# A 104-row rope product in the maximum pass, and the MLP's scale and shift one stage later

## The chip, the cores and the metric

The kernel runs as one program on the 8 cores of a Trainium2 chip (two dies of four cores); every core computes 128 latent and 16 context tokens and keeps all the latent keys. The time of a run is that of its slowest core, in device microseconds. Before the change: median 338.05 us of 3 runs (337.47 to 339.17).

## The reference

One layer of a diffusion transformer for 1024 latent and 128 context tokens, width 1024, float32:

- `mod = silu(c) @ w_ada + b_ada`, six sections of 1024: shift, scale, gate for attention, the same for the MLP, for two conditioning vectors (latent, context).
- `h = rmsnorm(x) * (1 + scale1) + shift1`, then one projection into q (256), compressed kv (128), a rope key (32) and the pooling input u (512).
- Multi-head latent attention with 8 heads: a score is `q_nope . k_nope + q_rope . k_rope`, the first part computed here against the 128-wide compressed keys (w_k is absorbed into q: `qc`), the second 32 wide (`qr`, `krT`). Softmax over 1024 latent + 128 cached context keys; context tokens read only context.
- A pooling mixer, the output projection `w_o`, gated residual; then `h2 = rmsnorm(x) * (1 + scale2) + shift2`, a squared-ReLU MLP (4096), gated residual and a last rmsnorm.

Outputs are the tokens of both kinds and the context's new keys.

## The kernel before

The order of work is one list, STEPS, written out by hand. Each engine walks through it and executes the functions that it has under a step's name, so one list sets the order of TensorE, VectorE, ScalarE and GpSimd alike. SyncE issues all DMAs in an order of its own (from L283 on).

**The modulation.** ADA_ORDER is scale1, shift1, scale2, shift2: sections 0 to 3 of `rows`. A section has 8 weight blocks of 128 x 1024. `rows(s, i)` (L891) multiplies block i of section s with the two silu vectors: four 256-column products side by side on 32 columns of the array each. `rows_out(s)` copies the two banks to SBUF (first half ScalarE L480, second VectorE L621), `cols_a(s)` and `cols(s)` (L912) turn the rows into columns by 8 tiny products, and VectorE writes `mod` (L627). Each section uses banks 0 and 1. The gates' sections are instead multiplied on VectorE (`gate`, L646): two products of 128 x 1024 for each of 8 blocks.

**The ring.** All these blocks, w_o, w1 and w2 stream through a ring of 8 slots of 512 KB, in the order of `stream`: ada 0 to 3, gate 0, w_o, w1 and w2. SyncE issues block n once block n - 8 has been used. Ahead of the first gate block it also waits for q's products and loads silu spread over all partitions.

**The stage ahead of attention.** q_a, q_sum, turn(0) (transposes of keys), then rows(2, 0..7), q_wide, turn(1), cols(2), q_b (L1008), turn(2), u (L1028, the pooling input, into banks 0 and 1), absorb (L1019), u.

**The maximum pass.** `top(h)` (L1063, L1064) computes for head h the 128 x 1152 scores in a cheap form, to find each query's maximum: three thirds of 384 keys, each a product of `qc_hi` (stationary, 128 rows) and one of `qr[0:32]` (stationary, 32 rows), fp32r. VectorE reduces them (L782) out of three banks; there are two sets of banks, and head h + 2 waits for the reduction of head h. rows(3, 0..5) stand after heads 0 to 5. Then top_c (the context's maximum) and top_t (transposes); VectorE writes the negated maxima into rows 96 to 103 of `qr` (L793, L795). rows(3, 6) and (3, 7) follow on TensorE.

`qr` and `krT` have 104 rows (STACK): 32 high parts, 32 high parts again or corrections, 32 low parts, and 8 rows for the maxima. Until top_t these 8 rows of `qr` are zero and those of `krT` one (memsets at the start, rows_set).

**The attention loop.** 18 half steps `lat(i)`, i.e. 9 key tiles by 2 groups of four heads: four products of 512 columns into one bank (L1082 to L1085, the last on all 104 rows), ScalarE's exponential (L550), and the products with the values two steps behind (L1090). GpSimd and VectorE add up the exponentials (L421, L806). BESIDE lists what stands beside a step: ctx and rows_out(3) at 1, cols(3) at 2, gate(0, 0..7) at 3 to 10, mix (the pooling mixer's product) at 12. After the loop: first w_o products (L1150), which wait for mix's copies (L754), sums, values, the other w_o products.

**The MLP** goes from some 202 us to 332 us and is not touched.

Of the kernel before, what the change touches and what calls it, by code (L numbers as in the profile page):

```python
# [14 lines left out]
F32, F32R = mybir.dt.float32, mybir.dt.float32r  # L15
# [13 lines left out]
H, NOPE, ROPE, VD = 8, 64, 32, 64  # L29
# [11 lines left out]
LKEY = LAT + PAST  # L41
# [23 lines left out]
for _i in range(4):  # L65
# [1 line left out]
STEPS += [("rows_out", 1), ("sq", 4), ("roots", (0, 4)), ("kv", 4), ("cols_a", 1), ("cols", 1), ("sq", 5), ("stat", 4), ("warm", 2), ("shift", 0), ("kv", 5), ("wide", 0), ("stat", 5),  # L67
          ("roots", (4, 6)), ("sq", 6), ("shift_out", 0), ("h", 0), ("norm", 0), ("kv", 6), ("sq", 7), ("kv", 7), ("stat", 6), ("sq", 8), ("kv", 8), ("unit", 0),
          ("norm", 1), ("q_a", 0), ("stat", 7), ("stat", 8), ("roots", (6, 9)), ("unit", 1), ("q_sum", 0), ("turn", 0), ("q_diag", 0), ("norm", 2)]
STEPS += [("rows", (2, i)) for i in range(DC)]  # L70
STEPS += [("q_wide", 0), ("rows_out", 2), ("turn", 1), ("unit", 2), ("cols_a", 2), ("cols", 2), ("q_b", 0), ("turn", 2), ("u", (0, 0)), ("u", (0, 1)), ("absorb", 0), ("u", (1, 0)), ("u", (1, 1))]

HALVES = 2 * (LKEY // P)
BESIDE_TOP = {h: [("rows", (3, h))] for h in range(6)}
BESIDE = {1: [("ctx", 0), ("rows_out", 3)], 2: [("cols_a", 3), ("cols", 3)], 12: [("mix", 0), ("mix", 1)]}
for _i in range(DC):
    BESIDE[3 + _i] = BESIDE.get(3 + _i, []) + [("gate", (0, _i))]
for _i in range(H):
# [21 lines left out]
def program(nc, a, ctx):  # L100
    def sb(name, shape, dt=F32):
        return ctx.enter_context(nc.sbuf_tensor(name, shape, dt))
# [72 lines left out]
    qc = [sb(f"qc_{i}", [P, H, N], F32R) for i in ("hi", "lo")]  # L175
    qr = sb("qr", [STACK, H, N], F32R)

    qc_ctx, qr_ctx = sb("qc_ctx", [P, H * COWN], F32R), sb("qr_ctx", [ROPE, H * COWN], F32R)
    mask, inv_count = sb("mask", [P, HW]), sb("inv_count", [P, G, HW])
    top, top_c = sb("top", [P, H]), sb("top_c", [P, 1])  # L180
    r2 = sb("r2", [P, 2, 2])
# [93 lines left out]
    with nc.Block() as block:  # L275

        @block.sync
        def _(sp):
            def weights(n):
                if n >= RING:  # L280
                    sp.wait_ge(*used(n - RING))
                kind, i, j = stream[n]
                sp.dma_start(ring[:, n % RING, :], source[kind](i, j)).then_inc(ring_in[n % RING], 16)  # L283

            def tile(t):
                sp.dma_start(x[:, t, :, :], a["x"][t]).then_inc(x_in[t], 16)

            sp.dma_start(cols[:, :], a["cols"]).then_inc(cols_in, 16)
            sp.dma_start(ident[:, :], a["ident"]).then_inc(ident_in, 16)
            for n in range(DC):  # L290
                weights(n)
            sp.dma_start(w_kv[:, :, :], a["w_kv"]).then_inc(w_kv_in, 16)
            for i in range(4):
                tile(TILES[i])
                if i == 0:

                    sp.wait_ge(silu_rows_set, 1)
                    sp.dma_start(a["silu"].rearrange("j c n -> c j n"), silu_rows).then_inc(silu_kept, 16)
                weights(DC + 2 * i)
                weights(DC + 2 * i + 1)  # L300
            tile(TILES[4])
            tile(TILES[5])
            sp.dma_start(rope_k[:, :, :, :], a["rope_k"]).then_inc(tabs_in, 16)
            sp.dma_start(kv_gain[:, :], a["kv_gain"]).then_inc(tabs_in, 16)
            sp.dma_start(keys[:, CACHE_T, :], a["cache_ckv"]).then_inc(tabs_in, 16)
            sp.dma_start(kr[:, CACHE_T, :, :], a["cache_krope"].unsqueeze(1).to_broadcast([PAST, 3, ROPE])).then_inc(tabs_in, 16)
            sp.dma_start(w_q, a["w_q"]).then_inc(w_q_in, 16)
            for t in TILES[6:]:
                tile(t)
            sp.dma_start(w_qb[:, :, :], a["w_qb"]).then_inc(w_qb_in, 16)  # L310
            sp.dma_start(rope_q[:, :, :], a["rope_q"]).then_inc(w_qb_in, 16)
            sp.dma_start(w_k[:, :, :], a["w_k"]).then_inc(w_qb_in, 16)
            for n in range(2 * DC, 3 * DC):
                weights(n)
            sp.dma_start(w_u, a["w_u"]).then_inc(w_u_in, 16)
            sp.dma_start(mask[:, :], a["mask"]).then_inc(w_u_in, 16)
            sp.dma_start(inv_count[:, :, :], a["inv_count"]).then_inc(w_u_in, 16)
            sp.dma_start(w_pool[:, :], a["w_pool"]).then_inc(w_u_in, 16)
            sp.dma_start(w_v[:, :], a["w_v"]).then_inc(w_v_in, 16)
            for n in range(3 * DC, len(stream)):  # L320
                if n == place["gate", 0, 0]:

                    sp.wait_ge(silu_kept, 16)
                    sp.wait_ge(qc_filled, 4)
                    sp.wait_ge(rope_lo, 1)
                    for j in range(2):
                        sp.dma_start(silu_wide[j], a["silu"][j].rearrange("c n -> (c n)").unsqueeze(0).to_broadcast([P, D])).then_inc(silu_wide_in, 16)
                weights(n)
                if n == place["w1", 0, 0]:

                    sp.wait_ge(keys_set, XT)
                    sp.dma_start(a["new_ckv"], keys[:, CTX_T, :]).then_inc(stored, 16)
                    sp.wait_ge(kr_set, 2 * XT)
                    sp.dma_start(a["new_krope"], kr[:, CTX_T, 0, :]).then_inc(stored, 16)
# [248 lines left out]
        def _(dve):  # L583
# [147 lines left out]
            def absorb(_):  # L731
                for i, (b, h) in enumerate(ABSORB):
                    dve.wait_ge(qc_hi, i + 1)
                    nc.vector.tensor_tensor(qc[1][:, h:h + 3:2, :], bank[b][:, 0:2 * N].rearrange("p (m n) -> p m n", m=2),
                                            qc[0][:, h:h + 3:2, :].bitcast(F32), ALU.subtract).then_inc(qc_lo, 1)

                dve.wait_ge(qr_set, 12)
                nc.vector.tensor_copy(qr_ctx[:, :].rearrange("p (h n) -> p h n", h=H), qr[0:ROPE, :, OWN:N].bitcast(F32)).then_inc(ctx_put, 1)

            def pool_in(at):  # L740
                r, i = at
# [132 lines left out]
        def _(pe):  # L874
            mm = nc.tensor.matmul

            def rows(at):

                s, i = at
                if at == (0, 0):  # L880
                    pe.wait_ge(silu_set, 2)
                if s and i == 0:

                    pe.wait_ge(mod_set, s)
                    if s == 3:
                        pe.wait_ge(u_set, 2)
                quarter, half = divmod(i, 2)
                w = block_in(pe, "ada", s, i)
                out = bank[quarter // 2][:, quarter % 2 * 256:(quarter % 2 + 1) * 256]
                for j in range(4):  # L890
                    op = mm(out[32 * j:32 * j + 32, :], silu[:, 4 * half + j, :], w[:, j * 256:(j + 1) * 256], start=half == 0, stop=half == 1,  # L891
                            skip_group_check=True)
                op.then_inc(ring_used, 1)
# [128 lines left out]
            def pool_in(at):  # L1022
                r, i = at
                pe.wait_ge(w_u_in, 64)
                pe.wait_ge(mod_set, 3)
                g = 2 * r + i
                for c in range(DC):
                    op = mm(bank[pool_bank[r]][:, i * HW:(i + 1) * HW], w_u[:, c, g * P:(g + 1) * P], h_own[:, c, :], start=c == 0, stop=c == DC - 1)  # L1028
                op.then_inc(u_filled, 1)
# [23 lines left out]
            def tops(h):  # L1053

                if h == 0:
                    pe.wait_ge(qc_lo, 4)
                    pe.wait_ge(qr_set, 12)
                    pe.wait_ge(t_lo, len(TURNS))
                if h >= 2:
                    pe.wait_ge(top_set, h - 1)  # L1060
                for i in range(3):
                    out, cut = bank[2 + 3 * (h % 2) + i][:, 0:third], slice(i * third, (i + 1) * third)
                    mm(out, qc[0][:, h, 0:OWN], keysT[0][:, cut], start=True, stop=False)  # L1063
                    op = mm(out, qr[0:ROPE, h, 0:OWN], krT[0:ROPE, cut], start=False, stop=True)  # L1064
                op.then_inc(m_filled, 1)

            def top_ctx(_):
                pe.wait_ge(top_set, H - 1)
                pe.wait_ge(ctx_put, 2)
                mm(bank[2][:, 0:P], qc_ctx[:, :], keysT[0][:, LKEY:KEYS], start=True, stop=False)  # L1070
                mm(bank[2][:, 0:P], qr_ctx[:, :], krT[0:ROPE, LKEY:KEYS], start=False, stop=True).then_inc(m_filled, 1)
                warm(5, 4)

            def top_rows(_):
# [219 lines left out]
```

## Time and profile before

| | |
|---|---|
| runs | 338.05 us median (337.47 to 339.17) |
| the profiled execution's own time | 339.57 us |
| its span, slowest core (core 7) | 337.8 us |
| spans of the other cores | 330.4 to 335.5 us |
| TensorE busy | 319.4 us (95%) |
| VectorE / ScalarE / GpSimd busy | 141.7 / 58.7 / 48.9 us |
| DMA | 76.51 MB, mean 227 GB/s |

The span is the time from the first to the last instruction on a core; the time of a run has 1.8 us beside it. The end of a matrix product is modelled, so that neighbouring products overlap in the rows: the distance between two starts says what one takes. The granted clock is 1.00 at 2.4 GHz and 0.50 at 1.2 GHz.

### The profile page before, as it was taken

The numbers are of one execution on the slowest core, as the hardware profiler recorded it, in microseconds if no ns is written. First come the engines' busy times: TensorE is split into PE (matmuls) and PEld (weight loads), VectorE is DVE, ScalarE is ACT, GpSimd is POOL, SyncE is SP. The second block draws the span as 40 slices with busy tenths as digits, with TensorE's granted clock in tenths as the row PEclk, the third lists the DMA queues.
The fourth block names the chain that finished last, engine by engine and source line by source line (L and its number), as shares of the span: only waits on it lengthen the run. The fifth ranks groups of instructions, "written<-read, shape, count | busy, mean of one in ns | idle before, by whom it ended". The sixth has DMA issues, their size and how long they took to land.

```text
span 337.8 us, 5477 instructions; the slowest of 8 cores (330.4 to 337.8 us)
## 1 busy us (share of the span) xinstructions
PE 319.4 (95%) x2264; PEld 270.4 (80%) x2264; DVE 141.7 (42%) x283; ACT 58.7 (17%) x146; POOL 48.9 (14%) x80
## 2 busy tenths in 40 slices
PE   5898999979999999999969999999999999999993
PEld 4477899948964346766649989999999999999992
DVE  3009438764543324399975342233033123300033
ACT  1011325333700000332310201000000000001023
POOL 0003020353044000134550230000000000000000
PEclk9599999959995555999989999999999999999996
DMA  6999999999743230343525364999999999998201
GB/s 148 315 320 353 326 308 332 345 319 336 273 160 115 89 123 6 120 124 124 169 83 149 111 245 144 316 299 327 336 296 301 330 321 294 319 334 286 90 3 70
DMA packets 22337, 76.51 MB, mean 227 GB/s; under 512 B 3096, under 2 KB 4392, under 8 KB 21928
## 3 DMA queue, kind: packets, MB, share of 16 engines
q1 hardware_dynamic: 22312, 76.16, 68.9%
q8 instruction: 18, 0.29, 0.3%
q14 instruction: 7, 0.06, 0.1%
HBM read 75.47 MB, written 0.68 MB: 225 GB/s over the span
## 4 chain that ended last, share of the span: by engine, by line
issue 44%; PE 41%; DVE 9%; DMA 3%; ACT 1%; SPq 0%; POOL 0%; POOLq 0%; DVEq 0%; ACTq 0%
PE bank L891 6%; PE bank L899 5%; PE bank L1064 4%; PE bank L1063 4%; DVE w_qu_then_tokens L646 4%; PE bank L945 4%; DMA ring<-in_w_ada 3%; PE bank L1150 3%; PE bank L1028 3%; PE bank L1160 2%; PE bank L912 2%; PE bank L1008 1%; DVE wg_kv_then_sums L660 1%; DVE sq_then_pool L588 1%; PE bank L1042 1%
## 5 line engine op out<-in xcount | busy, mean ns | idle before, releaser
L1188 PE MATMUL bank<-w_qu_then_tokens,ring 128*128 128x144 f32 x512 | 68.1, 286 | 0.7 <-POOL w_qu_then_tokens L462 0.4
L1188 PEld LDWEIGHTS bank<-w_qu_then_tokens,ring 128*128 128x128 f32 x512 | 64.8, 190 | 1.0 <-POOL w_qu_then_tokens L462 0.6
L1150 PE MATMUL bank<-wg_kv_then_sums,ring 128*128 128x144 f32 x480 | 63.7, 286 | 0.0
L1150 PEld LDWEIGHTS bank<-wg_kv_then_sums,ring 128*128 128x128 f32 x480 | 60.8, 190 | 0.0
L863 DVE TENSOR_TENSOR wg_kv_then_sums<-sq_then_pool 128x144 f32<-128x144 f32 x32 | 9.9, 308 | 92.0 <-ACT sq_then_pool L576 83.2
L576 ACT ACTIVATE sq_then_pool<-bank 128x144 f32<-128x144 f32 x32 | 9.3, 290 | 117.7 <-PE bank L1188 117.7
L891 PE MATMUL bank<-ring,silu 128*32 128x256 f32 x256 | 24.5, 503 | 3.5 <-DMA ring<-in_w_ada 3.5
L899 PE MATMUL bank<-ones 128*128 128x128 f32 x142 | 25.0, 330 | 1.4 <-POOL q_r L428 1.4
L899 PEld LDWEIGHTS bank<-ones 128*128 128x128 f32 x142 | 21.5, 232 | 5.6 <-issue 4.1
L646 DVE SCALAR_TENSOR_TENSOR w_qu_then_tokens<-ring,w_qb_then_gain 128x1024 f32<-128x1024 f32 x16 | 24.6, 1535 | 0.6
L945 PE MATMUL bank<-wg_kv_then_sums,x_then_p 128*128 128x160 f32 x144 | 21.4, 302 | 1.4 <-DVE wg_kv_then_sums L660 1.4
L550 ACT ACTIVATE x_then_p<-bank 128x512 f32<-128x512 f32 x18 | 10.8, 597 | 64.8 <-PE bank L1085 64.7
L945 PEld LDWEIGHTS bank<-wg_kv_then_sums,x_then_p 128*128 128x128 f32 x144 | 19.9, 190 | 1.9 <-DVE wg_kv_then_sums L660 1.7
L646 DVE SCALAR_TENSOR_TENSOR w_qu_then_tokens<-ring,w_kv_then_q 128x1024 f32<-128x1024 f32 x16 | 20.4, 1278 | 0.1
L782 DVE TENSOR_REDUCE top<-bank 128x1 f32<-128x1152 f32 x8 | 10.9, 1357 | 22.8 <-PE bank L1064 22.8
L345 POOL TENSOR_TENSOR r<-r,minus_half 128x2 f32<-128x2 f32 x2 | 1.4, 709 | 130.0 <-DVE r L771 130.0
L588 DVE TENSOR_REDUCE sq_then_pool<-sq_then_pool 128x128 f32<-128x1024 f32 x9 | 17.3, 1941 | 6.1 <-ACT sq_then_pool L470 6.1
L1090 PE MATMUL bank<-x_then_p,keys 128*128 128x512 f32 x36 | 18.1, 591 | 0.0
L891 PEld LDWEIGHTS bank<-ring,silu 128*32 128x32 f32 x256 | 7.5, 131 | 12.1 <-issue 8.7
L1064 PE MATMUL bank<-krT,qr 32*128 32x384 f32 x24 | 15.4, 642 | 0.0
L1063 PE MATMUL bank<-keysT_hi,qc_hi 128*128 128x384 f32 x24 | 15.3, 638 | 0.0
L1063 PEld LDWEIGHTS bank<-keysT_hi,qc_hi 128*128 128x128 f32 x24 | 6.4, 267 | 9.6 <-issue 9.6
(167 smaller groups left out, 364.0 us busy)
## 6 DMA issues: line engine op xcount, KB each, us to landing
ring<-in_w SPq DMA_DIRECT2D x64, 512.0 KB, 5.4
ring<-in_w_ada SPq DMA_DIRECT2D x32, 512.0 KB, 15.6
ring<-in_w_gate SPq DMA_DIRECT2D x16, 512.0 KB, 4.7
x_then_p<-in_x SPq DMA_DIRECT2D x9, 512.0 KB, 17.6
ring<-in_w_o SPq DMA_DIRECT2D x8, 512.0 KB, 3.6
w_qu_then_tokens<-in_w_u SPq DMA_DIRECT2D x1, 2048.0 KB, 20.2
w_qu_then_tokens<-in_w_q SPq DMA_DIRECT2D x1, 1024.0 KB, 17.0
w_qb_then_gain<-in_w_qb SPq DMA_DIRECT2D x1, 1024.0 KB, 12.8
```

Source lines behind the costliest of these rows:

```text
L550: nc.scalar.activation(pT[:, k, half * 512:(half + 1) * 512], bank[2 + i % 3], ACT.Exp, scale=SCALE).then_inc(p_set, 1)
L588: nc.vector.tensor_reduce(ssq[:, i % 2, :], sq[:, i % 2, :, :].rearrange("p c n -> p n c"), AX_X, ALU.add).then_inc(x_added, 1)
L646: op = nc.vector.scalar_tensor_tensor(products, w, 1.0, silu_wide[j], ALU.mult, ALU.mult, accum_out=gate_sum[:, i, d, j:j + 1])
L782: nc.vector.tensor_reduce(top[:, h:h + 1], banks[:, b:b + 3, 0:LKEY // 3], AX_XY, ALU.max).then_inc(top_set, 1)
L891: op = mm(out[32 * j:32 * j + 32, :], silu[:, 4 * half + j, :], w[:, j * 256:(j + 1) * 256], start=half == 0, stop=half == 1, skip_group_c ...
L899: mm(bank[b][:, 0:P], ones[:, :], ones[:, :], start=True, stop=True)
L945: op = mm(kv_out(i), x[:, t, c, :], wg_kv[:, kind_of(t), c, :], start=c == 0, stop=c == DC - 1, skip_group_check=True)
L1063: mm(out, qc[0][:, h, 0:OWN], keysT[0][:, cut], start=True, stop=False)
L1064: op = mm(out, qr[0:ROPE, h, 0:OWN], krT[0:ROPE, cut], start=False, stop=True)
L1090: mm(bank[5 + half], keys[:, k, :], pT[:, k, half * 512:(half + 1) * 512], start=k == 0, stop=k == LKEY // P - 1).then_inc(pv_done, 1)
L1150: op = mm(acc(i, d), w[:, d * P:(d + 1) * P], moving, start=first and any(held[0] == d for _, held in ACC[i]), stop=False, skip_group_chec ...
L1188: op = mm(bank[HIDDEN[f % 4]][:, 0:N], w[:, c * P:(c + 1) * P], h2[:, c, :], start=c == 0, stop=c == DC - 1)
```

## The change

The maximum pass multiplies all 104 rows of `qr` with all of `krT`, not the first 32; `qr_ctx` gets 104 rows and the waits for the two memsets. Section 2 (scale2) is multiplied in the maximum pass, all eight blocks, where section 3 had six; its copies are ahead of top_c, its columns beside step 0 of the attention loop. Section 3 (shift2) goes in pairs of blocks beside steps 2 to 5, its rows_out beside step 6, its columns beside step 7. SyncE issues section 2's blocks after w_v and not ahead of w_u, and u waits for two sections, not three.

```diff
-STEPS += [("rows", (2, i)) for i in range(DC)]
-STEPS += [("q_wide", 0), ("rows_out", 2), ("turn", 1), ("unit", 2), ("cols_a", 2), ("cols", 2), ("q_b", 0), ("turn", 2), ("u", (0, 0)), ("u", (0, 1)), ("absorb", 0), ("u", (1, 0)), ("u", (1, 1))]
+STEPS += [("q_wide", 0), ("turn", 1), ("unit", 2), ("q_b", 0), ("turn", 2), ("u", (0, 0)), ("u", (0, 1)), ("absorb", 0), ("u", (1, 0)), ("u", (1, 1))]
...
-BESIDE_TOP = {h: [("rows", (3, h))] for h in range(6)}
-BESIDE = {1: [("ctx", 0), ("rows_out", 3)], 2: [("cols_a", 3), ("cols", 3)], 12: [("mix", 0), ("mix", 1)]}
+BESIDE_TOP = {h: [("rows", (2, h))] for h in range(H)}
+BESIDE = {0: [("cols_a", 2), ("cols", 2)], 1: [("ctx", 0)], 6: [("rows_out", 3)], 7: [("cols_a", 3), ("cols", 3)], 12: [("mix", 0), ("mix", 1)]}
+for _i in range(4):
+    BESIDE[2 + _i] = BESIDE.get(2 + _i, []) + [("rows", (3, 2 * _i)), ("rows", (3, 2 * _i + 1))]
...
-STEPS += [("top_c", 0), ("top_t", 0), ("rows", (3, 6)), ("rows", (3, 7))]
+STEPS += [("rows_out", 2), ("top_c", 0), ("top_t", 0)]
...
-            for n in range(2 * DC, 3 * DC):
-                weights(n)
...
-            for n in range(3 * DC, len(stream)):
+            for n in range(2 * DC, len(stream)):
...
+                dve.wait_ge(rows_set, 2)
-                nc.vector.tensor_copy(... qr[0:ROPE, :, OWN:N] ...)
+                nc.vector.tensor_copy(... qr[:, :, OWN:N] ...)
...
-                    if s == 3:
+                    if s == 2:
                         pe.wait_ge(u_set, 2)
...
-                    op = mm(out, qr[0:ROPE, h, 0:OWN], krT[0:ROPE, cut], start=False, stop=True)
+                    op = mm(out, qr[:, h, 0:OWN], krT[:, cut], start=False, stop=True)
```

## Rows read from the trace of the kernel before

**Rows 1.** The page: granted TensorE clock in 40 slices of 8.4 us, tenths.
```profile
PEclk9599999959995555999989999999999999999996
```
**Rows 2.** The cores: span in us, mean granted clock.
```profile
core 0: 330.6 us, clock 0.932
...
core 7: 337.8 us, clock 0.911
```
**Rows 3.** Windows, core 7: stretch, length, busy time by engine, PEclk, DMA share, GB/s.
```profile
96.10:129.11 33.01, 33.01 (x98) 13.93 (x97) 10.03 (x8) 0.00 (x0) 8.26 (x15) 0.56 0.29 97
134.39:170.55 36.16, 36.16 (x142) 23.98 (x138) 29.83 (x38) 12.18 (x22) 13.92 (x8) 1.00 0.42 132
```
**Rows 4.** Timeline, TensorE, maximum pass: start us, us, engine, line, tiles, shapes, count.
```profile
98.33 0.64 PE L891 MATMUL bank<-ring,silu 128*32 128x256 f32 x8
98.90 0.44 PE L1063 MATMUL bank<-keysT_hi,qc_hi 128*128 128x384 f32 x1
99.27 0.43 PE L1064 MATMUL bank<-krT,qr 32*128 32x384 f32 x1
```
**Rows 5.** Timeline, TensorE, later in the same pass.
```profile
106.57 1.08 PE L891 MATMUL bank<-ring,silu 128*32 128x256 f32 x8
107.58 0.69 PE L1063 MATMUL bank<-keysT_hi,qc_hi 128*128 128x384 f32 x1
108.20 0.68 PE L1064 MATMUL bank<-krT,qr 32*128 32x384 f32 x1
```
**Rows 6.** Timeline, TensorE, scores of the attention loop.
```profile
135.19 0.40 PE L1085 MATMUL bank<-qr,krT 104*128 104x512 f32 x1
135.43 0.39 PE L1082 MATMUL bank<-qc_hi,keysT_hi 128*128 128x512 f32 x1
```
**Rows 7.** Timeline, weight loads (PEld): one of the pass, one of the scores.
```profile
99.27 0.18 PEld L1064 LDWEIGHTS bank<-krT,qr 32*128 32x128 f32 x1 [0.18 <-issue]
...
135.19 0.19 PEld L1082 LDWEIGHTS bank<-qc_hi,keysT_hi 128*128 128x128 f32 x1
```
**Rows 8.** Timeline, TensorE, the stage ahead of the pass.
```profile
69.46 1.22 PE L992 MATMUL bank<-ones,q_sq 128*128 128x2 f32 x8 [2.46 <-ACT q_sq L520]
...
72.08 5.59 PE L891 MATMUL bank<-ring,silu 128*32 128x256 f32 x64
...
80.53 4.17 PE L1008 MATMUL bank<-qn,w_qb_then_gain 128*128 128x144 f32 x32
```
**Rows 9.** Timeline, VectorE, the same stage.
```profile
74.24 0.43 DVE L710 TENSOR_SCALAR diag<-ident,q_r 128x128 f32<-128x128 f32 x2
74.70 0.97 DVE L675 SCALAR_TENSOR_TENSOR kv<-bank,r_tok,shift_kv 128x160 f32<-128x160 f32 x3
```
**Rows 10.** Timeline, TensorE of core 4: q_b in a half-clock spell.
```profile
76.62 5.84 PE L1008 MATMUL bank<-qn,w_qb_then_gain 128*128 128x144 f32 x32
```
**Rows 11.** Timeline: VectorE and TensorE from the last reduction to the attention loop.
```profile
129.22 1.36 DVE L782 TENSOR_REDUCE top<-bank 128x1 f32<-128x1152 f32 x1 [2.34 <-PE bank L1064]
...
132.89 1.28 DVE L793 SCALAR_TENSOR_TENSOR qr<-bank,ident 8x512 fp32r<-8x512 f32 x2 [2.11 <-PE bank L1077]
...
134.39 0.50 PE L1082 MATMUL bank<-qc_hi,keysT_hi 128*128 128x512 f32 x1
```
**Rows 12.** Timeline: first gate product, end of the gates, first w_o products.
```profile
140.56 1.21 DVE L646 SCALAR_TENSOR_TENSOR w_qu_then_tokens<-ring,w_kv_then_q 128x1024 f32<-128x1024 f32 x1
...
171.22 0.17 DVE L652 TENSOR_TENSOR mod<-gate_sum,cols 128x16 f32<-128x16 f32 x1
...
173.65 5.86 PE L1150 MATMUL bank<-w_qu_then_tokens,ring 128*128 128x144 f32 x32 [3.10 <-DVE w_qu_then_tokens L754]
```
**Rows 13.** Timeline, TensorE, attention loop: the columns of one section.
```profile
138.59 1.84 PE L912 MATMUL bank<-pick,mod_rows 128*128 128x2 f32 x16
```
**Rows 14.** The page's DMA issues: KB each, median us to landing.
```profile
ring<-in_w_gate SPq DMA_DIRECT2D x16, 512.0 KB, 4.7
...
ring<-in_w_o SPq DMA_DIRECT2D x8, 512.0 KB, 3.6
```

More of the change, by code:

```diff
@@ L176, in program @@
     qr = sb("qr", [STACK, H, N], F32R)
-    qc_ctx, qr_ctx = sb("qc_ctx", [P, H * COWN], F32R), sb("qr_ctx", [ROPE, H * COWN], F32R)
+    qc_ctx, qr_ctx = sb("qc_ctx", [P, H * COWN], F32R), sb("qr_ctx", [STACK, H * COWN], F32R)
     mask, inv_count = sb("mask", [P, HW]), sb("inv_count", [P, G, HW])
@@ L737, in absorb @@
                 dve.wait_ge(qr_set, 12)
-                nc.vector.tensor_copy(qr_ctx[:, :].rearrange("p (h n) -> p h n", h=H), qr[0:ROPE, :, OWN:N].bitcast(F32)).then_inc(ctx_put, 1)
+                dve.wait_ge(rows_set, 2)
+                nc.vector.tensor_copy(qr_ctx[:, :].rearrange("p (h n) -> p h n", h=H), qr[:, :, OWN:N].bitcast(F32)).then_inc(ctx_put, 1)
             def pool_in(at):
@@ L1024, in pool_in @@
                 pe.wait_ge(w_u_in, 64)
-                pe.wait_ge(mod_set, 3)
+                pe.wait_ge(mod_set, 2)
                 g = 2 * r + i
@@ L1058, in tops @@
                     pe.wait_ge(t_lo, len(TURNS))
+                    pe.wait_ge(rows_set, 2)
                 if h >= 2:
@@ L1070, in top_ctx @@
                 mm(bank[2][:, 0:P], qc_ctx[:, :], keysT[0][:, LKEY:KEYS], start=True, stop=False)
-                mm(bank[2][:, 0:P], qr_ctx[:, :], krT[0:ROPE, LKEY:KEYS], start=False, stop=True).then_inc(m_filled, 1)
+                mm(bank[2][:, 0:P], qr_ctx[:, :], krT[:, LKEY:KEYS], start=False, stop=True).then_inc(m_filled, 1)
                 warm(5, 4)
```

## The prediction

> **What bounds the kernel now.** I read the page's slices first, then the cores, then the TensorE timeline of the slow stretch. The slices show TensorE nearly always busy and the granted clock at 5 tenths (1.2 of 2.4 GHz) in slices 13 to 16 [rows 1]; the cores differ by their clock, the slowest being core 7 with 337.8 us against 330.6 on core 0 [rows 2]. The windows put a name to the slow stretch: the maximum pass takes 33.01 us at a mean clock of 0.56, the attention loop after it 36.16 us at 1.00 [rows 3]. The chain of waits runs through TensorE there, so this pass sets the end.
>
> Inside the pass TensorE is "busy" yet slow. At the full clock a product of 384 columns comes every 0.37 us (98.90 to 99.27) [rows 4]. In the scores of the attention loop, also fp32r, 512 columns take 0.24 us (135.19 to 135.43) [rows 6]. The weight loads say why: in the maximum pass each load begins only with its own product, after idle load time (99.27, 0.18 idle); in the scores it begins while the product ahead still streams (load at 135.19, back to back) [rows 7]. The one difference in kind is that the maximum pass alternates 128-row and 32-row stationaries, the scores 128-row and 104-row ones. At the half clock the same product comes every 0.62 us (107.58 to 108.20) and a weight block of "rows" takes 1.01 [rows 5].
>
> **Part 1, the early stage: rows(2) and cols(2) leave it.** Before, TensorE starts q_sum at 69.46, rows(2) at 72.08 for 5.59, q_b at 80.53 [rows 8]. Without them q_b waits for VectorE: krT's correction, then diag at 74.24 for 0.43, then three kv rows 74.70 + 0.97 = 75.67 [rows 9], then the qn product (about 0.45), so q_b starts near 76.2: 4.3 us earlier. What the removed work covered is now idle, and this costs clock. Core 7 was at half clock here already, for most of slice 9, 67.6 to 76.0 [rows 1]; core 4 shows what a q_b in a half-clock spell costs, 5.84 us where core 7 took 4.17 [rows 8, 10]. With only transposes and tiny products between 72 and 76 I expect q_b to start at half clock on every core. The price lies between 0 and about 3.2 us (half of a 6.4 us spell, as core 7's was by 1 us windows, 69.6 to 76); nearest is core 4's 1.7, and I take 2.3, since the spell starts nothing busy. The gain is 4.3 - 2.3 = 2.0. turn(2) is ready near 80.6 by the same VectorE chain and q_b ends near 82.5, so no second wait. The pass starts at 96.1 - 2.0 = 94.1. Of the DMAs, the eight rows(2) blocks now stand behind w_u, the tables and w_v on SP's queue; those arrive earlier, and the blocks themselves are wanted 20 us later, so this costs 0. The eight rows(3) blocks then wait for ring slots freed in the pass, and are wanted from the third attention step on: 0.
>
> **Part 2, the maximum pass.** 48 products. With the load under the stream, a product lasts its 384 columns, 384/512 of 0.233 = 0.175, and I take 0.18; the ends are 0.16 and 0.233 (a 512-column product). That makes 8.6 us (7.7 to 11.2). Eight rows(2) blocks between heads at 0.57 (98.33 to 98.90 [rows 4]) make 4.6. Sum 13.2, 1.65 per head; VectorE's reduction of 1.36 per head [rows 11] with two sets of banks stays just below that, so TensorE still sets the pace, but with only 0.3 to spare. The two added waits (rows_set) are for memsets at the kernel's start, 0, and qr_ctx's copy has 128 columns either way. The clock: a mean of 0.56 over 33.01 [rows 3] is 4.0 us at full clock and 29.0 at half, so it fell 4 us into the pass, and what preceded the fall is a stream in which 384 columns occupy under half of each 0.37 us, half of it on 32 rows. The new stream is as dense as the scores that held 1.00 [rows 3], so I expect 1.00.
>
> The Trainium skill, "TensorE: Matmul & The Clock Gate", speaks against this part twice: in LDWEIGHTS it says that a 32x128 load takes as long as a 128x128 one, and in Part 3 that a load overlaps a running product only when their row groups differ, which 104 and 128 rows don't do. By it a product would stay at 0.37 and the pass at 22 us or more. The first sentence agrees with the trace (0.18 and 0.19 [rows 7]); the second does not, as the scores' loads overlap on shared rows.
>
> After the pass: VectorE ends the eighth reduction 0.8 after the last block (it runs beside it), copies mod_rows (0.69, newly here, ahead of top_c), reduces top_c (0.28); transposes 0.4; the first half of 132.89's 1.28 [rows 11]. That is about 3.0 us at full clock against 5.28 (129.11 to 134.39). Attention starts at 94.1 + 13.2 + 3.0 = 110.3, where it was 134.39: 24.1 earlier.
>
> **Part 3, the attention loop gets longer.** TensorE gains eight rows(3) blocks (4.6 at 0.57, about 4.0 back to back) and one more cols section (1.84 with its modelled end, some 1.7 [rows 13]); it ran 36.16, so about 42. VectorE is the other bound. Its gate products went from 140.56 (6.2 into the loop) to 171.22, then an addition and mix, and TensorE waited 3.10 for it to 173.65 [rows 12]. A gate block needs the ring slot of a rows(3) block, and these are now multiplied after step 2: lat 0 and cols end 2.6 into the loop, step 1 and ctx 4.0, step 2 5.9, first block 6.4, then 3.6 to 4.7 to land [rows 14], so the first gate product starts near 10.2 instead of 6.2. Then 29.5 us of gates and additions, 0.8 for rows_out(3) and cols(3), 2.5 for the last addition and mix: 43. And cols(3), asked for on TensorE about 20 into the loop, needs VectorE's rows_out(3), which stands behind three gate products and comes near 21 to 22: TensorE waits 1 to 2, ending at 43 to 44. I take 43.8 where it was 39.26: +4.5. If VectorE had no such queue this would be 42, and if the gates land with 4.7 each and every second one is slow (2.28 instead of 1.22, as beside GpSimd now), 48.
>
> **Part 4, the rest.** From 173.65 to 337.8 nothing is changed: 164.15. Core 7 loses 1.7 in it, as 3.10 us idle [rows 12] were followed by half clock (the 8 in slice 21 [rows 1]); this may go, and a like spell may appear after the sparse stretch around cols(3). Between -1.5 and +2; I take 0.
>
> Sum: 110.3 + 43.8 + 164.15 = 318.2 us of span, 19.6 less than 337.8. The profiled execution's time was 339.57, so 320.0; the median of the runs lies 1.5 below that one, 338.05, so I forecast **318.5**. The same sum on core 0 gives 313, so the slowest core still sets the time through its early clock.
>
> **Rivals.** (a) The load hides, the clock falls anyway. Rows blocks and VectorE's near-tie thin the stream; what speaks for it is that all cores shown fell here. 48 x 0.34 (384 columns at 1.2 GHz plus 0.02) + 8 x 1.01 = 24.4 instead of 13.2, and 1.5 in the tail: 331. (b) The load does not hide although the clock holds (the skill's rule): 48 x 0.37 + 4.6 = 22.4, +9.2: 328. Against it: rows 6 and 7. (c) Slower than before: neither load nor clock changes, because the exposed load has another cause than row height (qc as stationary, 384 columns). The pass stays 33.0 + 2 blocks of 1.01 and a tail of 4.5, 1.2 more than 38.3; the early stage gives 2.0, the attention loop takes 4.5: +3.7, 342. It decides from products at 0.58 us or more. (d) The attention loop is bound by late gates, 48 us: 322.7.
>
> **How the numbers follow.** Forecast 0.68 (own range 313.5 to 322), (a) 0.13, (b) 0.05, (c) 0.04, (d) 0.10. The range 312 to 329 takes in the bounds of the likeliest case (-2.3 early, -1.5 late, -0.9 products; +2.6 products, +2 late), (d) and (b); (a) lies mostly outside. A measurement here tells 0.5% (1.7 us) from no change. Faster by more 0.95, within 0.01, slower 0.04.
>
> **What would show it.** Part 1: q_b starting 3.5 us or more earlier in the chain, at granted clock 0.50. Part 2: products 0.16 to 0.23 us apart, loads back to back, granted clock 1.00 through the pass, its length near 13. Part 3: first gate product near 10 us into the loop, a TensorE wait ahead of the second half of cols(3), loop to first w_o product near 44. Wrong if products stay over 0.3 us apart, if the clock falls in the pass, or if VectorE's reduction sets the pace (over 1.8 per head).

## The result, and the profile after

The changed kernel takes 343.42 us (median of 4 runs, 342.46 to 344.10), where the kernel before takes 337.76 in the runs beside it: a ratio of 1.0175, 95% interval 1.0114 to 1.0236. It is slower by 1.1 to 2.4%; I had forecast 318.5 us, 6% faster, and a range of 312 to 329. The profiled execution took 343.96 us; core 2 is the slowest, with a span of 342.2. The ratios here and below leave out executions in which the cores of one die ran longer at a lower clock than those of the other.

First the page's slices, of TensorE's busy tenths and of its granted clock, to be held against [rows 1].

```profile
PE   7889999769999999999999999999999999999993
...
PEclk9999989958888678778888888888999999999995
```

The stretch at 5 tenths in slices 13 to 16 is gone, as I had said. In its place the clock reads 6 to 8 from slice 10 to slice 28, nearly half of the kernel. The cores say that this is no single core's bad luck (span in us, mean granted clock; before, [rows 2], no core was below 0.911):

```profile
core 0: 340.6 us, clock 0.884
...
core 2: 342.2 us, clock 0.871
...
core 7: 339.3 us, clock 0.878
```

What the clock is there, the windows of core 2 show (columns as in [rows 3]; in the counts of TensorE an fp32 product stands twice, an fp32r one once):

```profile
73.00:74.00 1.00, 1.00 (x6) 0.99 (x6) 0.91 (x3) 0.82 (x5) 0.00 (x0) 0.50 1.10 340
...
79.00:80.00 1.00, 1.00 (x11) 1.00 (x10) 0.02 (x1) 0.53 (x2) 0.00 (x0) 1.00 0.00 0
...
81.00:82.00 1.00, 1.00 (x9) 1.00 (x8) 0.96 (x3) 0.00 (x0) 0.00 (x0) 0.81 0.00 0
...
242.00:243.00 1.00, 1.00 (x10) 1.00 (x10) 0.15 (x1) 0.00 (x0) 0.00 (x0) 1.00 1.18 373
...
94.53:114.02 19.49, 18.71 (x128) 12.17 (x128) 12.91 (x13) 0.60 (x1) 8.31 (x15) 0.81 0.64 192
...
204.00:236.00 32.00, 32.00 (x219) 32.00 (x218) 6.88 (x15) 1.75 (x6) 0.00 (x0) 0.81 0.79 249
244.00:300.00 56.00, 56.00 (x460) 56.00 (x458) 16.45 (x35) 4.08 (x14) 0.00 (x0) 1.00 0.97 311
```

Half clock in the spell ahead of q_b, a moment of full clock, and then 0.81 of 2.4 GHz (1.95 GHz) from 80.5 to 241.6 us: through u, the maximum pass, the attention loop, w_o and the first third of the MLP, broken only by two spells at half clock in the attention loop (116.0 to 122.8 and 143.3 to 146.7). Then 1.00 again, in the middle of an MLP whose work does not change. All eight cores show it, from between 78.4 and 81.6 us until between 240.1 and 242.8. I call it **the hold** below. The kernel before, in its profile, does the same MLP work at full clock, 263 rows of products in the 32 us in which the held core does 219 (core 7 of before, same window):

```profile
204.00:236.00 32.00, 32.00 (x263) 32.00 (x262) 9.34 (x20) 2.61 (x9) 0.00 (x0) 1.00 0.86 281
```

Now the pass, in the TensorE timeline of core 2 (columns as in [rows 4]); it answers to [rows 4, 5, 8, 12, 13].

```profile
67.72 0.80 PE L992 MATMUL bank<-ones,q_sq 128*128 128x2 f32 x8 [2.47 <-ACT q_sq L519]
...
72.57 0.85 PE L997 MATMUL bank<-diag,ones 128*128 128x144 f32 x2 [2.57 <-DVE diag L709]
...
74.92 5.85 PE L1008 MATMUL bank<-qn,w_qb_then_gain 128*128 128x144 f32 x32
...
94.53 0.51 PE L1064 MATMUL bank<-keysT_hi,qc_hi 128*128 128x384 f32 x1
94.87 0.37 PE L1065 MATMUL bank<-krT,qr 104*128 104x384 f32 x1
95.07 0.37 PE L1064 MATMUL bank<-keysT_hi,qc_hi 128*128 128x384 f32 x1
95.27 0.37 PE L1065 MATMUL bank<-krT,qr 104*128 104x384 f32 x1
...
114.02 0.55 PE L1083 MATMUL bank<-qc_hi,keysT_hi 128*128 128x512 f32 x1 [0.78 <-DVE qr L793]
115.19 2.91 PE L912 MATMUL bank<-pick,mod_rows 128*128 128x2 f32 x16
...
168.01 4.90 PE L1151 MATMUL bank<-w_qu_then_tokens,ring 128*128 128x144 f32 x32
```

The reader is to see three things. q_b starts at 74.92 where it started at 80.53 [rows 8], with two waits of 2.5 us ahead of it and in a half-clock spell (5.85 us); part of the difference is the core, as q_a's products end at 64.81 here and at 66.56 on core 7 of before. In the pass a product comes every 0.20 us (94.87, 95.07, 95.27) where it came every 0.37 and later every 0.62 [rows 4, 5]; its load lies wholly under the product ahead (the e1 rows below show one), though both use the same rows of the array. And the pass with its tail takes 19.49 us, 94.53 to 114.02, where it took 38.3 [rows 3, 11]. So 18.8 us are won there, and more than that is lost later: the attention loop takes 54.0 us to the first w_o product (39.3 before), and the rest 174.2 (164.15 before).

### The profile page after: what moved, and what is told of

It is laid out like the page before. It is cut to its first block, busy times and chain, and to the rows that moved or that the text cites. A ratio compares the mean times of both kernels' runs of the same rounds, so it can differ in the third digit from the quotient of the medians.

```text
span 342.2 us, 5480 instructions; the slowest of 8 cores (338.3 to 342.2 us)
## 1 busy us (share of the span) xinstructions
PE 325.0 (95%) x2264; PEld 286.5 (84%) x2264; DVE 139.2 (41%) x283; ACT 59.2 (17%) x146; POOL 46.5 (14%) x80
## 4 chain that ended last, share of the span: by engine, by line
PE 42%; issue 42%; DMA 9%; DVE 4%; ACT 1%; SPq 1%; POOL 0%; POOLq 0%; DVEq 0%; ACTq 0%
DMA ring<-in_w_ada 9%; PE bank L1091 6%; PE bank L891 4%; PE bank L1028 3%; PE bank L1161 3%; PE bank L1151 3%; PE bank L899 2%; PE bank L912 2%; PE bank L1083 2%; PE bank L1064 2%; PE bank L945 2%; PE bank L1008 2%; PE bank L1086 2%; PE bank L1084 2%; PE bank L1085 2%
## 5 line engine op out<-in xcount | busy, mean ns | idle before, releaser
L1189 PE MATMUL bank<-w_qu_then_tokens,ring 128*128 128x144 f32 x512 | 72.3, 298 | 0.4 <-POOL w_qu_then_tokens L461 0.3
L1189 PEld LDWEIGHTS bank<-w_qu_then_tokens,ring 128*128 128x128 f32 x512 | 68.9, 200 | 0.8 <-POOL w_qu_then_tokens L461 0.5
L1151 PE MATMUL bank<-wg_kv_then_sums,ring 128*128 128x144 f32 x480 | 67.1, 296 | 0.0
L1151 PEld LDWEIGHTS bank<-wg_kv_then_sums,ring 128*128 128x128 f32 x480 | 64.2, 199 | 0.0
L645 DVE SCALAR_TENSOR_TENSOR w_qu_then_tokens<-ring,w_kv_then_q 128x1024 f32<-128x1024 f32 x16 | 21.8, 1360 | 4.1 <-DMA ring<-in_w_gate 3.9
L891 PE MATMUL bank<-ring,silu 128*32 128x256 f32 x256 | 21.0, 422 | 2.2 <-DMA ring<-in_w_ada 2.0
L1091 PE MATMUL bank<-x_then_p,keys 128*128 128x512 f32 x36 | 22.5, 722 | 0.0
L645 DVE SCALAR_TENSOR_TENSOR w_qu_then_tokens<-ring,w_qb_then_gain 128x1024 f32<-128x1024 f32 x16 | 21.5, 1344 | 0.6
L891 PEld LDWEIGHTS bank<-ring,silu 128*32 128x32 f32 x256 | 5.9, 113 | 11.6 <-issue 6.1
L1083 PE MATMUL bank<-qc_hi,keysT_hi 128*128 128x512 f32 (+1 forms) x19 | 14.5, 762 | 0.8 <-DVE qr L793 0.8
L420 POOL TENSOR_TENSOR wg_kv_then_sums<-wg_kv_then_sums,x_then_p 128x512 f32<-128x512 f32 x7 | 10.9, 1561 | 27.9 <-ACT x_then_p L549 27.9
L469 ACT ACTIVATE sq_then_pool<-x_then_p 128x1024 f32<-128x1024 f32 x9 | 9.4, 1055 | 26.1 <-DMA x_then_p<-in_x 26.1
## 6 DMA issues: line engine op xcount, KB each, us to landing
w_qu_then_tokens<-in_w_u SPq DMA_DIRECT2D x1, 2048.0 KB, 19.5
```

What stands on the lines that cost most here:

```text
L420: nc.gpsimd.tensor_tensor(p_sum[:, 1, :], prev, pT[:, k, 512:1024], ALU.add).then_inc(sum_ctx, 1)
L645: op = nc.vector.scalar_tensor_tensor(products, w, 1.0, silu_wide[j], ALU.mult, ALU.mult, accum_out=gate_sum[:, i, d, j:j + 1])
L1083: mm(out, keysT[0][:, at], qc[0][:, heads, cut], start=True, stop=False)
L1091: mm(bank[5 + half], keys[:, k, :], pT[:, k, half * 512:(half + 1) * 512], start=k == 0, stop=k == LKEY // P - 1).then_inc(pv_done, 1)
L1151: op = mm(acc(i, d), w[:, d * P:(d + 1) * P], moving, start=first and any(held[0] == d for _, held in ACC[i]), stop=False, skip_group_chec ...
L1189: op = mm(bank[HIDDEN[f % 4]][:, 0:N], w[:, c * P:(c + 1) * P], h2[:, c, :], start=c == 0, stop=c == DC - 1)
```

## The experiments

The counts of held pairs take all executions. The hold comes to **pairs of cores**, (0 1), (2 3), (4 5), (6 7): counted by a mean clock below 0.90, the two of a pair had it together or not at all in every execution of the study, and in the traces it begins and ends on both within 0.3 us. The changed kernel was held in 15 of 16 pairs (4 executions of 4 pairs); the kernel before, in the runs made beside the experiments, in 13 of 128 (by their mean clock alone, as no trace of those was taken). Two executions had pairs that were slower still, which no trace explains: two pairs of the kernel before at 371 to 379 us (clock 0.77 to 0.80) and two of `e5` at 358 to 365 (0.81 to 0.84). "Distance" is the time from the end of q_a's products to the start of q_b's, 10.0 to 10.5 us in the changed kernel and 11.8 to 14.0 in the one before, 12.6 on most of its cores.

**One part alone.** `e1_rope_only` is the kernel before with the 104-row product and nothing moved:

```diff
-op = mm(out, qr[0:ROPE, h, 0:OWN], krT[0:ROPE, cut], start=False, stop=True)
+op = mm(out, qr[:, h, 0:OWN], krT[:, cut], start=False, stop=True)
```

> The kernel before with the 104-row rope product alone; sections 2 and 3 stay where they were. In the changed kernel the granted clock sits at 0.81 on every core from about 79 to about 242 us, which no row of before shows. Theory A (the sparse stretch from 65 to 75 us, left when rows(2) and cols(2) went, and the return to dense products on all cores, sets the 0.81 off): here no 0.81, the maximum pass some 14 to 15 us instead of 33, lat loop as before, so 338 - 20 = 316 to 320 us. Rival B (the dense 104-row pass sets it off, or any faster TensorE does): 0.81 from the pass on, 335 to 345 us. Rival C (the transfers that stop near 78 us set it off): no 0.81 either, since the transfers run to 90 us as before.

316.35 us, ratio 0.9351 (0.9293 to 0.9408), held in 1 of 16 pairs. Core 2 of it, in the TensorE timeline (the last line is a weight load, PEld):

```profile
92.71 0.46 PE L1065 MATMUL bank<-keysT_hi,qc_hi 128*128 128x384 f32 x1
...
93.19 0.34 PE L1065 MATMUL bank<-keysT_hi,qc_hi 128*128 128x384 f32 x1
93.37 0.34 PE L1066 MATMUL bank<-krT,qr 104*128 104x384 f32 x1
...
93.19 0.19 PEld L1066 LDWEIGHTS bank<-krT,qr 104*128 104x128 f32 x1
```

A product every 0.18 us (93.19 to 93.37); the 104-row load runs from 93.19 to 93.38, while the product ahead streams. The pass and its tail take 16.5 us (92.71 to 109.22) at full clock: 21.8 us less than [rows 3, 11], and the run is 22.0 us shorter. The product does on its own all that Part 2 promised, and the hold is no more frequent than before. `e10_rope_again`, the same kernel on another chip:

> The 104-row product alone once more, as the mark for the other kernels of this call on the same chip. Theory L: 315 to 317 us with few pairs held at 0.81, as rows(2) lie between the gap and q_b. Rival: it was luck of the earlier chip, and half of the pairs or more are held.

316.47 us, 0.938 (0.9342 to 0.9418), 1 pair of 24 held.

`e2_move_only` is the changed kernel with the 32-row product back:

> The changed kernel with 32 rows in the rope products again (pass and context), so the move alone. Theory A: 0.81 from about 79 us as in the changed kernel, q_b and u slower, the pass at 0.50 or 0.81 with exposed loads (over 25 us), in all 355 to 370 us. Rival B: no 0.81, 338 + 3.7 = 340 to 343 us. Rival C: as A.

361.46 us, ratio 1.0706 (1.0619 to 1.0793), 17 of 20 pairs held. The move alone brings the hold, without any 104-row product in the pass.

**Filling what the removed rows left idle.** Extra products of a matrix of ones with itself on TensorE, into a bank that is free, in three ways:

```diff
# e3_fill: both;  e5_fill_first: the first only;  e6_fill_second: the second only
-("unit", 1), ("q_sum", 0), ("turn", 0), ("q_diag", 0)
+("unit", 1), ("fill", 20), ("q_sum", 0), ("turn", 0), ("fill", 20), ("q_diag", 0)
```

> The changed kernel with 20 products of ones by ones (128 columns, 128 rows, into the unused bank 0) ahead of q_sum and 20 more behind turn(0), so TensorE is busy in the two gaps of 2.6 us. Theory A: the clock neither falls to 0.50 at 68 us nor comes to 0.81 at 79; 311 to 317 us. Rival B: 0.81 all the same, in or near the pass, 335 us or more. Rival C: 0.81 at 79 us all the same, 338 us or more.

323.38 us, 0.9567 (0.9492 to 0.9643), 0 of 20 pairs held. The fills (4.6 us each) overrun the 2.5 us waits, q_b starts 11.8 us after q_a, and the half-clock spell ahead of it is gone. Two things had changed together, so I took them apart.

> The changed kernel with 20 products of ones ahead of q_sum only (they take 4.6 us, so they fill and overrun the first idle gap of 2.5). Theory A1 (0.81 is set off where several cores come back from 0.50 to 1.00 while they run dense fp32 products of real data, as q_b): the clock falls to 0.50 a few us later than in the changed kernel, around 72 to 74, comes back within q_b or u, and 0.81 follows: 342 us or more. Theory A2 (the long stretch without work, over 10 us from 64 to 75, sets it off, whatever the clock did): half of the stretch is gone, no 0.81, 316 to 322 us.

> The changed kernel with 20 products of ones behind turn(0) only, in the second gap. Theory A1: the clock falls at about 68 us and comes back near the end of the ones or in q_b; where it is back ahead of q_b no 0.81 follows, and the cores part into 340 and 318 us by where they came back; I expect most to come back before q_b ends, so a mixed result. Theory A2: no 0.81, 316 to 322 us.

e5: 343.73 us, 13 of 20 pairs held. e6: 341.82, 5 of 20. In e5's profiled execution two pairs are held and two are not, which gives the price of the hold within one run. Its cores, and windows of core 7:

```profile
core 0: 321.3 us, clock 0.959
core 1: 315.9 us, clock 0.975
core 2: 339.9 us, clock 0.888
core 3: 340.7 us, clock 0.878
core 4: 311.9 us, clock 0.985
core 5: 317.1 us, clock 0.974
core 6: 340.7 us, clock 0.888
core 7: 338.3 us, clock 0.893
...
14.00:79.00 65.00, 60.61 (x527) 53.77 (x520) 38.03 (x73) 20.68 (x48) 17.13 (x36) 1.00 0.98 323
...
80.00:81.00 1.00, 1.00 (x8) 1.00 (x7) 0.67 (x2) 0.94 (x3) 0.00 (x0) 0.81 0.19 61
```

Same program, same moment: the held cores end at 339.9 us on average, the others at 316.6, so the hold costs some 23 us. (Cores 3 and 4 are 28.8 apart, but the unheld cores alone differ by 9.4.) The unheld core 4 runs the changed order with pass and tail in 17.5 us (89.52 to 107.04) and the loop in 42.6. It also ended a theory: cores 2, 6 and 7 were held without any half-clock spell ahead of q_b (core 7 at 1.00 from 14 to 79 us, above). A return from half clock is not what sets it off.

**Other causes.** `e4_dma` loads the x tiles once more behind section 2's blocks, so that the DMA queues don't fall still at 78 us as in the changed kernel:

> The changed kernel with the nine tiles of x (4.5 MB) loaded once more, in place and unused, behind section 2's blocks, so that the transfers do not stop near 78 us but run to some 92. Rival C (the stop of the transfers sets the 0.81 off): no 0.81, 311 to 318 us. Theory A and rival B: 0.81 from 79 us, 341 to 346 us as the changed kernel.

342.92 us, 1.0131 (1.0064 to 1.0198), 21 of 24 held, with transfers under way from 78 to 90 us (DMA share 0.97 or more on core 2, where the changed kernel has 0.08 or less): it is not the transfers' stopping.

`e9_fill_fit` uses 11 products in each place, the length of the waits:

```diff
+("fill", 11), ("q_sum", 0), ("turn", 0), ("fill", 11), ("q_diag", 0)
```

> The changed kernel with 11 products of ones ahead of q_sum and 11 behind turn(0), 2.5 us each, the length of the gaps. Over the runs so far the share of core pairs (0 1, 2 3, 4 5, 6 7) that end at 334 us or more, at a mean clock under 0.90, was 15 of 16 for the changed kernel, 13 of 20 with the first gap filled, 5 of 20 with the second, 0 of 20 with both, 0 of 12 with 36 ones right ahead of q_b. Theory L (a pair is held at 0.81 when real dense fp32 products follow some 10 us with little work): few pairs or none; 316 to 320 us, the 4 us of overrun of the 20-product version gone. Rival (chance by chip only): as many pairs as in the changed kernel.

341.25 us, 1.0119 (1.0061 to 1.0178), 16 of 24 held. TensorE pauses for 0.8 us at most there, with no spell at half clock (windows of core 0), and still:

```profile
73.00:74.00 1.00, 1.00 (x9) 0.77 (x8) 0.21 (x1) 0.91 (x6) 0.22 (x1) 1.00 1.04 348
...
77.00:78.00 1.00, 0.89 (x7) 0.68 (x6) 0.97 (x4) 0.00 (x0) 0.36 (x2) 0.92 0.70 283
79.00:80.00 1.00, 1.00 (x7) 1.00 (x6) 0.60 (x2) 0.94 (x3) 0.00 (x0) 0.81 0.31 107
```

So neither the idle stretch nor the half clock is the cause; e3 had helped by something else. What e3 did and e9 does not is to make q_b later. `e11_gap_late` is e9 with eight ScalarE copies (8.7 us), one behind the other, which TensorE waits for ahead of w_o, to see whether an idle stretch elsewhere brings a hold:

```diff
+act.wait_ge(sum_lat, 1)
+act.wait_ge(sum_ctx, 1)
+for g in range(8):
+    if g:
+        act.wait_ge(gap_done, g)
+    nc.scalar.activation(pT[:, 0, :], pT[:, 0, :], ACT.Copy).then_inc(gap_done, 1)
...
+pe.wait_ge(gap_done, 8)
```

> As the kernel with 11 + 11 ones, and TensorE waits for eight copies on ScalarE (some 8.5 us) between the attention loop and the first w_o products; nothing else needs them. Theory L: the same event at another place: the cores go to 0.50 in the gap, come back in the w_o products, and most pairs go to 0.81 some 4 to 6 us behind the gap, for about 160 us; 345 to 352 us. Rival (only the stretch around q_b does it): no 0.81, 325 to 330 us.

350.94 us, 1.0408 (1.0359 to 1.0457), 19 of 24 held, in the trace all three from 78 us on. The fourth pair of the trace stood idle for 9.6 us (core 0), fell to half clock at this late gap and came back to 1.00 with no 0.81; the other four unheld pairs end at 324 to 330 us, with mean clocks of 0.949 and more.

`e14_late_start` holds all DMAs back by 100 products of ones, some 25 us, to see whether the hold goes by the time since the start:

```diff
+sp.wait_ge(go, 1)
...
+warm(99)
+mm(bank[6][:, 0:P], ones[:, :], ones[:, :], start=True, stop=True).then_inc(go, 1)
```

> The changed kernel, with every transfer of SyncE held back until TensorE has done 100 products of ones, so that the whole kernel runs 12 to 24 us later. If the hold hangs on the work around q_b and u: nine pairs in ten held, from about 80 us plus the shift, 355 to 365 us. If it hangs on the time since the program's start (80 us): it comes at 80 us, in the middle of the kv products, or not at all.

368.53 us, 1.0934 (1.0846 to 1.1022), 15 of 16 held, now from between 103.5 and 106.3 us until 267 to 268. Core 3, with q_b starting at 100.03 (windows):

```profile
106.00:107.00 1.00, 1.00 (x8) 1.00 (x7) 0.49 (x2) 0.72 (x2) 0.00 (x0) 0.81 0.00 0
```

The hold moves with the work. In the changed kernel and in e9 it comes 4 to 8 us behind the start of q_b on the same core, here 4 to 6.

**Moving q_b.** `e7_fill_at_qb` puts 36 products of ones (8 us) right ahead of q_b:

```diff
-("unit", 2), ("q_b", 0)
+("unit", 2), ("fill", 36), ("q_b", 0)
```

> The changed kernel with 36 products of ones right ahead of q_b, both gaps left as they are. The half-clock spell stays; the clock comes back while TensorE multiplies ones. Theory A1: no 0.81 (or on single cores only); the ones cost 10 to 13 us, q_b and u run at 1.00: 322 to 328 us. Theory A2: 0.81 all the same from about 85 us, 350 us or more.

330.43 us (328.54 to 332.27), 0 of 12 held, distance 18 to 20. The late q_b costs time, the hold is gone. The sharper pair has e9's two fills and 18 more products, in one kernel ahead of u and in the other ahead of q_b:

```diff
# e13_fill_u
+("q_b", 0), ("turn", 2), ("fill", 18), ("u", (0, 0))
# e15_fill_qb
+("unit", 2), ("fill", 18), ("q_b", 0)
```

> As the kernel with 11 + 11 ones (16 of 24 pairs held at 0.81, from 77.5 to 80.5 us on its cores) with 18 more ones (about 4.2 us) between turn(2) and the first u products. q_b is not moved. Theory U (the hold is set off when u follows the dense work of kv and q_a too closely; in the kernels so far u starts 14 to 16 us behind q_a's end where pairs are held often, 16.5 us and more behind it where they seldom are): u starts some 18 us behind q_a, few or no pairs held, 320 us. Theory Q (q_b's closeness to q_a sets it off): held as often as without the ones, from about 78 to 80 us, 342 us or more.

> As the kernel with 11 + 11 ones with 18 more ones (4.2 us) right ahead of q_b. Theory U and theory Q: few or no pairs held, 320 us. If only a stretch with fewer ones (11 + 11 against 20 + 20) but not their place or the delay mattered, it would be as the 20 + 20 kernel, too; held pairs in half or more of the cases would put both theories down and leave chance of the chip.

e13: 344.66 us (344.00 to 345.46), 15 of 24 held, from 77.5 us, before u begins. e15: 324.92 us, ratio 0.9654 (0.9564 to 0.9744), 0 of 16 held. Their TensorE timelines, core 2 of e13:

```profile
72.88 4.19 PE L1008 MATMUL bank<-qn,w_qb_then_gain 128*128 128x144 f32 x32
...
77.96 4.98 PE L899 MATMUL bank<-ones 128*128 128x128 f32 x36
...
82.77 5.96 PE L1028 MATMUL bank<-h_then_heads,w_qu_then_tokens 128*128 128x176 f32 x32
```

and core 3 of e15:

```profile
69.81 2.62 PE L899 MATMUL bank<-ones 128*128 128x128 f32 x22
...
74.42 4.18 PE L899 MATMUL bank<-ones 128*128 128x128 f32 x36
78.44 4.09 PE L1008 MATMUL bank<-qn,w_qb_then_gain 128*128 128x144 f32 x32
82.36 0.49 PE L972 MATMUL bank<-ident,keys 128*128 128x128 f32 x3
...
83.02 4.94 PE L1028 MATMUL bank<-h_then_heads,w_qu_then_tokens 128*128 128x176 f32 x32
```

In e13 u is put off, q_b is not, and the hold comes (u takes 5.96 us for what takes 4.94 in e15, as it is already held). In e15 only q_b's place differs, 4 us later, and no pair of 16 is held. Between these two it is q_b's place that decides.

**Getting the last of it.** `e8_rope_fill` is e1 with 11 products ahead of q_sum; `e12_rope_fill2` adds 12 ahead of w_o, to keep the clock up there:

```diff
# e8
+("fill", 11), ("q_sum", 0)
# e12, besides
-pe.wait_ge(mix_set, 2 * G)
...
+warm(12, 3)
+pe.wait_ge(mix_set, 2 * G)
```

> The 104-row product alone (sections as before) plus 11 products of ones ahead of q_sum (2.5 us, the length of the gap). Both theories: no 0.81; the half-clock spell at 68 to 74 us, which costs the cores 1 to 3 us in rows(2), is gone: 312 to 315 us against 316.35 for the 104-row product alone.

> The 104-row product alone plus 11 ones ahead of q_sum and 12 ones into a free bank between the attention loop and the first w_o products, where TensorE waits for VectorE's mix. The half-clock spells at 68 to 74 and at 146 to 152 us go: 312 to 315 us, 1 to 3 us less than the 104-row product alone. If those spells were off the path of the slowest core: 316 us.

e8: median 334.33 us, but from 316.94 to 337.12, with 4 of 20 pairs held; distance 11.8 to 12.2. e12: 317.61 us, 0.939 (0.934 to 0.944), 4 of 24 held. Neither beats e1. (e8 ran on a chip where the kernel before, too, was held in 6 of 28 pairs; e12 and e10 shared one, with 4 and 1 of 24.)

All kernels by distance:

| kernel | distance, us | pairs held |
|---|---|---|
| e11, e9, e13 | 8.8 to 9.1 | 19/24, 16/24, 15/24 |
| changed, e2, e4, e14 | 9.9 to 10.5 | 15/16, 17/20, 21/24, 15/16 |
| e5 | 10.3 to 11.3 | 13/20 |
| e6 | 9.9 on one core, 11.6 on seven | 5/20 |
| e3 | 11.8 | 0/20 |
| e8, e12 | 11.8 to 12.2 | 4/20, 4/24 |
| e1, e10 | 11.8 to 13.8 | 1/16, 1/24 |
| before | 11.8 to 14.0 | 13/128 |
| e15, e7 | 12.7 to 20 | 0/16, 0/12 |

Up to 11.3 us, 62 to 94% of the pairs were held; from 11.8 on, at most one in five; e6 lies between, with one in four. (Distances are those of the profiled executions; the counts are of all. e6's profiled execution had no held pair.) The distance is not all of it: e9, e11 and e13 stand nearer than the changed kernel, e2, e4 and e14, and were held less (50 of 72 pairs for 68 of 76), so what lies between the two stages may count too, and how is open.

The traces show one thing more, which no experiment was made for: the hold goes by the **later** of a pair's two cores. In all 27 held pairs of the traces it begins 3.9 to 5.5 us after that core has started q_b, where by each core's own q_b it is 4.0 to 8.2. And in the eight kernels up to 11.3 us, 23 of the 25 pairs whose cores started q_b within 2.0 us of each other were held, but only 2 of the 7 whose cores were 2.4 us or more apart. (Each core's times count from its own start; the edges of the hold say that the two of a pair agree to some 0.2 us.) So it may be the dense work of two neighbouring cores falling together, near q_a, that brings it; this was found by looking back and is not tested. Falling together is not enough by itself: e3, e15 and the kernel before have such pairs within 0.5 us in their traces, and none of them was held. The chip counts as well: before was held in 6 of 28 pairs on one chip and in 1 of 28 on another. Why a pair of cores gets the lower clock for some 162 us (160.5 to 163.6 on all held cores), the traces can't show; that it goes by current is an assumption that nothing here tested.

## Why the prediction was wrong

The failed step is the clock. Part 2 says of the new pass "so I expect 1.00", and Part 4 says that from the first w_o product on "nothing is changed: 164.15" and takes 0 of a range from -1.5 to +2. Both read the clock as a thing of two levels, full or half, set by the stage at hand. The changed order has a third, 0.81, which starts around the end of q_b and lasts through u, the pass, the attention loop and w_o into the MLP. Point by point, on core 2:

- **Part 1, right on q_b, with a size off; the consequence missed.** q_b began at clock 0.50 on all eight cores, as forecast, at 74.92 on core 2 and 73.27 on core 7, where I had 76.2. Counted from q_a's end it came 0.5 us later than forecast (10.1 for 9.6). I took the earlier start for a gain of 2.0 us. The hold ate it: from q_a's end to the pass core 2 takes 29.7 us, core 7 of before 29.5, and e5's unheld core 4 26.2. That the pass starts near my 94.1 all the same, at 94.53, is luck, as this core left q_a 1.7 us before core 7 of before. By e13 and e15 the nearness to q_a makes the hold likely: rows(2) and cols(2) had kept q_b some 2.5 us further from q_a.
- **Part 2, right in mechanism and size.** Products at 0.18 us in e1 (0.18 forecast), pass and tail 16.5 us there (16.2 forecast), loads hidden. In the changed kernel the same work at 0.81 takes 19.5, so attention starts at 114.0, not 110.3: 3.7 late. On e5's unheld core 4 it starts at 107.0. The half clock of before did come from the sparse stream: in e1 nothing else changed and the pass stays at full clock.
- **Part 3, near in size, wrong on what bounds the loop.** I had 43.8 us, set by VectorE; e5's unheld core 4 took 42.6 (107.04 to 149.60), which is TensorE's own work, my "about 42". Its first gate product comes 10.15 us into the loop (10.2 forecast), but TensorE waits neither ahead of cols(3) nor ahead of w_o; the 1 to 2 us that I had added for it are not there. The held core 2 took 54.0: 10.2 late. There the first gate product stands 13.8 us into the loop, waiting 3.90 us on its transfer, and cols(2) takes 2.91 us where I had 1.84 [rows 13], for TensorE is at half clock from 116.0 to 122.8. VectorE in the loop of core 2:

```profile
127.83 1.46 DVE L645 SCALAR_TENSOR_TENSOR w_qu_then_tokens<-ring,w_kv_then_q 128x1024 f32<-128x1024 f32 x1 [3.90 <-DMA ring<-in_w_gate]
...
155.90 0.18 DVE L651 TENSOR_TENSOR mod<-gate_sum,cols 128x16 f32<-128x16 f32 x1
```

The gates end at 155.90, 12.1 us ahead of w_o (before, 2.4: [rows 12]), so here too it is not VectorE that bounds the loop but TensorE, at 0.81 and for 10.2 us at 0.50.

- **Part 4, wrong.** 174.2 us for 164.15: 10.0 late. The 44 fewer products in 32 us of the MLP (219 rows for 263) are 17% of the speed. Over the 74 us from w_o's start to the end of the hold that is an estimated 12 us, less the 1.7 that core 7 of before had lost there to half clock.

Together 3.7 + 10.2 + 10.0 = 23.9 of the 24.0 us between 342.2 and 318.2 (each figure is rounded). The hold's own share is larger by the 1.7 us that core 2 was ahead at q_a. Without the hold my sum nearly stands: e5's four unheld cores ended at 311.9 to 321.3, and e3, which has 9 us of fill, took 323.4.

**The rivals.** (c), slower than before at 342, came near the time by another road: its condition, products at 0.58 us or more, did not occur (0.20). (a) is out, the half clock does not come back in the pass; (b) too, the load hides; and (d), as the gates are done 12.1 us early. So the rule of the Trainium skill, "TensorE: Matmul & The Clock Gate", Part 3, that a load overlaps only a product in other row groups, is not borne out by either kernel: at full clock a load of 104 or 128 rows hides under a product on the same rows.

The rival that was missing stands in the Trainium skill: "TensorE: Matmul & The Clock Gate", Part 1, in the note on the peak-current limiter, says that a whole die goes to 13/16 of its clock, 1.95 GHz, once three of its cores run dense matmuls, and stays there while the load lasts. The trace agrees on the level (0.81) and that it is a state beside full and half. It differs on three points: the clock falls by pairs of cores, not dies (e5: two pairs of four, one on each die); the kernel before runs dense on all eight cores through the MLP at 1.00 (263 products in the window above); and the hold ends after some 162 us while the same MLP goes on. I had passed over the rule because of that second point, which the trace of before did show. That was too quick: with 0.81 from the pass to the end, the 224 us from 94.1 to 318.2 would take 16/13 of their time, 52 more, by that rule; even at 1 in 10 it belonged beside (c), and the chance of slower above 0.04. The runs of before, 337.47 to 339.17, hid it as well: an execution of that kernel with a held pair takes 350 us or more, and none of these was one.

**The better version.** e1, the 104-row product alone: 316.35 and 316.47 us on two chips, 6.2 to 6.5% faster than before and 8% faster than the changed kernel. The move is not only dangerous but brings nothing: e15, with the move and no hold, takes 324.9, some of it its fills, and the unheld cores of the changed kernel (311.4 and 323.9, one pair of one execution) and of e5 (311.9 to 321.3) are no better than e1's eight (309.6 to 314.7).

## What to carry to other kernels

Where a change makes TensorE denser or moves dense stages closer together, give the clock a term of its own, and look at the mean clock of each core in all runs, and at windows of a slow one for a level between 0.5 and 1.0, before pricing any stage. Run each half of a two-part change alone: here one half was worth 22 us, the other took back 27. And when an early stage is freed of work, ask what the later one then stands next to, not only what it saves.

## What the runs showed of the hardware that I had not expected

- A level of 0.81 that comes to pairs of cores, begins 3.9 to 5.5 us after the later core of the pair has started q_b and lasts some 162 us, also over idle stretches and half-clock spells in between (e11). In e5's trace it costs some 23 us.
- In this kernel it is likely (62 to 94% of pairs) when q_b starts within 11.3 us of q_a's end and rare from 11.8 us on. A TensorE pause of 9.6 us in another place brought none (e11), and neither the transfers (e4) nor the time since the start (e14) decide it.
- Products of ones with ones, 4 to 8 us of them, did not set it off: e7 and e15 have them right ahead of q_b and hold none of 28 pairs. That agrees with the Trainium skill, "TensorE: Matmul & The Clock Gate", Part 1, by which operands of all ones don't trip the limiter.
- Work can be worth more where it stands than its time: with the 5.6 us of rows(2) in front of q_b [rows 8] 13 of 128 pairs were held, with them moved into the maximum pass (e2) 17 of 20.
